# Start of a two-block transformer kernel: the S5 table work reordered among the modulation products, with other forms of its transposes and of one feature evacuation

## What was changed

The item "rows" comes behind the second modulation product. The table pieces move: VectorE's first `s5_drive` goes from behind product 0 to behind columns 0, and the last `s5_lags` and `s5_table_t` from behind the first `turn_quad` to behind columns 6, with what stands between moved to suit. `s5_natural` uses 64 matmuls of 128 columns in place of 256 of 64, and ScalarE evacuates each bank in four pieces of 64 partitions and not in one. The two sines of the rotary angles come ahead of the product loop on ScalarE, the squares of x one product later. `turn_parts` scales and shifts a bank by two operations of 128x512 and not by four of 128x128. Four of the first low parts come ahead of the first `turn_quad`, where it was two.

```diff
--- before.py
+++ after.py
@@ -368,7 +368,7 @@
             else:
                 n_cols += 1
                 m.read = ("cols_full", n_cols)
-        mod_items = [("mod", 0), ("rows",), ("mod", 1), ("cols", 0)]
+        mod_items = [("mod", 0), ("mod", 1), ("rows",), ("cols", 0)]
         for n in range(2, 8):
             mod_items += [("mod", n), ("cols", n - 1)]
         mod_items.append(("cols", 7))
@@ -1086,8 +1086,6 @@
                 if kind == "mod":
                     gemm(mods[n], lambda k, t: silu_c[:, k, :])
                 elif kind == "cols":
-                    if n == 0:
-                        pe.wait_ge(sem("consts"), 16 * CONSTS)
                     pe.wait_ge(sem("mod_chunk"), E.due("mod_chunk"))
                     bank = begin("dve_free")
                     for k in range(4):
@@ -1108,14 +1106,14 @@
 
             def s5_natural():
                 pe.wait_ge(sem("bc_in_td0_out"), 64)
-                by_group = ident[:, :].rearrange("p (r g) -> p g r", g=2)
                 for z in range(4):
-                    by_col = tb_nat[:, z].rearrange("g (p i) -> g i p" if z < 2 else "g (i p) -> g i p", i=16)
-                    for i0 in (0, 8):
+                    split = "g (p j x) -> g j x p" if z < 2 else "g (j x p) -> g j x p"
+                    by_row = tb_nat[:, z].rearrange(split, j=8, x=2)
+                    for j0 in (0, 4):
                         n, bank = tp_bank("act_tp")
-                        for i in range(8):
-                            for g in range(2):
-                                mm = pe.matmul(bank[64 * g:64 * g + 64, i * PAIRS:(i + 1) * PAIRS], by_col[:, i0 + i], by_group[:, g],
+                        for j in range(4):
+                            for x in range(2):
+                                mm = pe.matmul(bank[64 * x:64 * x + 64, j * P:(j + 1) * P], by_row[:, j0 + j, x], ident[:, :],
                                                start=True, stop=True)
                         to_act(n, mm)
 
@@ -1144,10 +1142,9 @@
                                 if n == 7 and z == 1 and x == 1:
                                     mm.then_inc(sem("tp_full"), E.up("tp_full"))
 
-            s5_pieces = {("mod", 0): [s5_natural], ("cols", 0): [lambda: s5_table_b(0)], ("cols", 1): [lambda: s5_table_t(0)],
-                         ("cols", 2): [lambda: s5_table_b(1)], ("cols", 3): [lambda: s5_table_t(1)],
-                         ("cols", 4): [lambda: s5_table_b(2)], ("cols", 5): [lambda: s5_table_t(2)],
-                         ("mod", 7): [lambda: s5_table_b(3)]}
+            s5_pieces = {("mod", 0): [s5_natural], ("cols", 1): [lambda: s5_table_b(0)], ("cols", 2): [lambda: s5_table_t(0)],
+                         ("cols", 3): [lambda: s5_table_b(1), lambda: s5_table_t(1)], ("cols", 4): [lambda: s5_table_b(2)],
+                         ("cols", 5): [lambda: s5_table_t(2), lambda: s5_table_b(3)], ("cols", 6): [lambda: s5_table_t(3)]}
             for item in mod_items:
                 project(item)
                 for piece in s5_pieces.get(item, ()):
@@ -1193,7 +1190,6 @@
                 if l == 0:
                     pe.wait_ge(sem("diag_ready"), E.due("diag_ready"))
                     turn_quad(0)
-                    s5_table_t(3)
 
                 def turn_rows(c, s):
                     if s < 3:
@@ -1866,6 +1862,9 @@
             f(s_lam[:, 3], s_lam[:, 3], ACT.Exp).then_inc(sem("act_step"), E.up())
             f(s_lam[:, 5], s_lam[:, 5], ACT.Sin).then_inc(sem("act_step"), E.up())
             f(s_lam[:, 6], s_lam[:, 6], ACT.Sin).then_inc(sem("s5_trig"), E.up("s5_trig"))
+            act.wait_ge(sem("trig_args"), E.due("trig_args"))
+            f(trig[:, 0, :], angle[:, 0, 0:48], ACT.Sin).then_inc(sem("act_step"), E.up())
+            f(trig[:, 1, :], angle[:, 1, 0:48], ACT.Sin).then_inc(sem("trig_ready"), E.up("trig_ready"))
 
             def keep_gate(m, l, c):
 
@@ -1893,6 +1892,8 @@
                         evac(mods[n], keep)
                     else:
                         keep(0, None, 0, take("gemm_full"))
+                        for s in range(mods[7].slots):
+                            round_hi(mods[7].q0 + s + RING)
                 elif kind == "cols":
                     nonlocal g_n
                     g_n += 1
@@ -1952,10 +1953,16 @@
 
             def s5_natural():
                 for z in range(4):
-                    dst = tb_raw[z // 2][:, z % 2].rearrange("p r i -> p i r")
-                    for i0 in (0, 8):
-                        bank = take_turn()[:, :].rearrange("p (i r) -> p i r", r=PAIRS)
-                        f(dst[:, i0:i0 + 8], bank, ACT.Copy, scale=-1.0 if z == 3 else 1.0).then_inc(sem("act_tp"), E.up("act_tp"))
+                    dst = tb_raw[z // 2][:, z % 2].rearrange("p r (j x) -> p x j r", x=2)
+                    for j0 in (0, 4):
+                        bank = take_turn()
+                        src = bank[:, :].rearrange("p (j r g) -> p g j r", j=4, g=2)
+                        for g in range(2):
+                            for x in range(2):
+                                last = g and x
+                                f(dst[64 * g:64 * g + 64, x, j0:j0 + 4], src[64 * x:64 * x + 64, g], ACT.Copy, scale=-1.0 if z == 3 else 1.0) \
+                                    .then_inc(sem("act_tp" if last else "act_step"), E.up("act_tp" if last else "act_step"))
+                act.wait_ge(sem("act_step"), E.cnt["act_step"])
                 act.wait_ge(E.last_sem(), E.last_count())
                 act.nop().then_inc(sem("raw_in"), E.count("raw_in"))
 
@@ -1981,18 +1988,8 @@
                 act.wait_ge(E.last_sem(), E.last_count())
                 f(stat2[:, 0:4], stat[:, 0:4], ACT.Sqrt, bias=eps[:, 0:1], scale=1.0 / D).then_inc(sem("sd_ready"), E.up("sd_ready"))
 
-            def trig_out():
-                act.wait_ge(sem("trig_args"), E.due("trig_args"))
-                f(trig[:, 0, :], angle[:, 0, 0:48], ACT.Sin).then_inc(sem("act_step"), E.up())
-                f(trig[:, 1, :], angle[:, 1, 0:48], ACT.Sin).then_inc(sem("trig_ready"), E.up("trig_ready"))
-
-            def first_his():
-                for u in range(4):
-                    round_hi(mods[7].q0 + u + RING)
-
-            s5_pieces = {("mod", 0): [s5_natural, trig_out, x_sums], ("mod", 1): [lambda: s5_table_b(0)],
-                         ("mod", 3): [lambda: s5_table_b(1)], ("mod", 5): [lambda: s5_table_b(2)],
-                         ("mod", 7): [lambda: s5_table_b(3), first_his]}
+            s5_pieces = {("mod", 0): [s5_natural], ("mod", 2): [x_sums, lambda: s5_table_b(0)],
+                         ("mod", 4): [lambda: s5_table_b(1)], ("mod", 5): [lambda: s5_table_b(2)], ("mod", 6): [lambda: s5_table_b(3)]}
             for item in mod_items:
                 project(item)
                 for piece in s5_pieces.get(item, ()):
@@ -2044,8 +2041,6 @@
                         f(d.hi, d.raw, ACT.Copy).then_inc(sem("hi_ready"), E.up("hi_ready"))
                 else:
                     hi_quad(0)
-                    for u in range(4, RING):
-                        round_hi(mods[7].q0 + u + RING)
 
                 def rows_hi(c, s):
                     if s < 3:
@@ -2553,10 +2548,15 @@
                     for t in range(first, tiles):
                         bank = turned()[:, :].rearrange("p (k t) -> p k t", t=P)
                         d = dst.at(k, 4, slice(t * P, (t + 1) * P))
-                        for j in range(4):
-                            name = "raw_ready" if j == 3 else "dve_step"
-                            ts(d.raw[:, j], bank[:, j], scale(t)[:, k + j:k + j + 1], shift(t)[:, k + j:k + j + 1], ALU.mult, ALU.add) \
-                                .then_inc(sem(name), E.up(name))
+                        if scale is None:
+                            dve.tensor_copy(d.raw, bank).then_inc(sem("raw_ready"), E.up("raw_ready"))
+                        else:
+                            tt(d.raw, bank, along(scale(t)[:, k:k + 4], P), ALU.mult) \
+                                .then_inc(sem("dve_step" if shift else "raw_ready"), E.up("dve_step" if shift else "raw_ready"))
+                        if shift is not None:
+                            dve.wait_ge(E.last_sem(), E.last_count())
+                            tt(d.raw, d.raw, along(shift(t)[:, k:k + 4], P), ALU.add) \
+                                .then_inc(sem("raw_ready"), E.up("raw_ready"))
                         todo.append((d, "feat_part" if t == tiles - 1 and not first else "dve_step"))
                         if len(todo) > 1:
                             take_rest(*todo[-2])
@@ -2922,13 +2922,13 @@
                 turn_skip(8)
                 dve.wait_ge(sem("trig_ready"), 1)
 
-            s5_pieces = {("mod", 0): [s5_first, lambda: s5_drive(0)], ("mod", 1): [lambda: s5_read(0)],
-                         ("cols", 0): [lambda: turn_skip(4), lambda: s5_drive(1)],
```

(16 more changed lines are left out.)

## The computation

```python
def modulation(cond, w_mod, b_mod):
    m = jax.nn.silu(cond) @ w_mod + b_mod        # per layer 2048 x 6144: shift, scale, gate
...
# s5_mixer: what the tables are built from
lam_bar = jnp.exp(lam * dt)
b_bar = ((lam_bar - 1.0) / lam)[..., None] * lax.complex(b_re, b_im)
c_mat = lax.complex(c_re, c_im)
...
# first_block, layer 0: h = (rms_norm(x, norm_w) * (1 + scale) + shift) @ w_in, for x and for ctx
```

## Baseline

| | before |
|---|---|
| time, median of 3 | 3978.54 us (3973.09 to 3984.96) |
| profiled execution | 3978.54 us, span 3976.8 us |
| TensorE / VectorE / ScalarE busy, whole span | 96% / 62% / 41% |
| first slices of 99.4 us, PE busy tenths | 6, 8, then 9 in nearly all of the 40 |
| 40 to 60 us: PE / DVE / ACT busy, GB/s | 17.64 / 19.32 / 13.89 of 20 us, 390 |
| 80 to 100 us | 12.34 / 8.75 / 1.09 of 20 us, 396 |
| 120 to 140 us | 13.82 / 18.68 / 7.93 of 20 us, 400 |
| 180 to 200 us | 20.00 / 14.91 / 5.83 of 20 us, 79 |
| VectorE, 128x512 from PSUM times a broadcast column (L2604) | mean 684 ns |
| VectorE, four 128x128 scale-and-shift of one bank (L2447) | 1.37 us |

### Profiler output for the unedited kernel

The page is one execution under the profiler, slowest core; times in us unless marked ns, Lnnn a source line. Parts: engine busy times, 40 slices in busy tenths (PEclk is TensorE's granted clock), DMA queues, the critical chain, the costliest instruction groups (busy, mean ns, idle before and its releaser), DMA issues. The chain is left out here.

```text
span 3976.8 us, 49649 instructions
## 1 busy us (share of the span) xinstructions
PE 3798.6 (96%) x19825; PEld 3037.0 (76%) x19825; DVE 2471.0 (62%) x3550; ACT 1646.8 (41%) x2274; POOL 151.8 (4%) x244
## 2 busy tenths in 40 slices
PE   6899999999999999989989999999988989999998
PEld 3688887787887887547778888888877878888887
DVE  6977786577776665765755544555595555544554
ACT  3322233424444443513455534544444455434543
POOL 2000000000000001022000000000000000000000
PEclk9999999999999999989999999999989999999999
DMA  9566564254863676234536666655634646656664
GB/s 376 218 201 202 185 196 158 80 182 151 275 195 103 206 232 197 94 112 145 187 124 186 184 194 190 183 188 190 216 136 149 206 128 186 187 193 187 184 201 159
DMA packets 352562, 722.13 MB, mean 182 GB/s; under 512 B 24064, under 2 KB 26436, under 8 KB 347488
## 3 DMA queue, kind: packets, MB, share of 16 engines
q1 hardware_dynamic: 331872, 637.74, 50.8%
q0 software_dynamic: 18784, 79.22, 5.7%
q10 hardware_dynamic: 1696, 2.26, 0.2%
HBM read 689.34 MB, written 26.37 MB: 180 GB/s over the span
## 5 line engine op out<-in xcount | busy, mean ns | idle before, releaser
L2498 DVE TENSOR_TENSOR ring_r<-ring,ring_r 128x1024 fp32r<-128x1024 f32 (+1 forms) x984 | 1188.3, 1218 | 1077.5 <-ACT ring_r L1672 1066.1
L1672 ACT ACTIVATE ring_r<-ring 128x1024 fp32r<-128x1024 f32 (+1 forms) x984 | 1028.6, 1054 | 1625.9 <-DMA ring<-in_w_in 408.0
L953 PE MATMUL acc<-ring_r,feat_hi 128*128 128x512 f32 x5120 | 1591.7, 392 | 14.8 <-DVE feat_lo L2547 8.1
L953 PEld LDWEIGHTS acc<-ring_r,feat_hi 128*128 128x128 f32 x5120 | 961.3, 189 | 219.8 <-issue 14.4
L953 PE MATMUL acc<-ring_r,feat_lo 128*128 128x512 f32 x2560 | 1001.5, 391 | 0.0
L953 PE MATMUL acc<-ring_r,hid_t_hi 128*128 128x512 f32 x2048 | 632.1, 390 | 0.0
L953 PEld LDWEIGHTS acc<-ring_r,feat_lo 128*128 128x128 f32 x2560 | 482.9, 189 | 101.3
L953 PEld LDWEIGHTS acc<-ring_r,hid_t_hi 128*128 128x128 f32 x2048 | 383.9, 188 | 79.3
L953 PE MATMUL acc<-ring_r,hid_t_lo 128*128 128x512 f32 x1024 | 398.9, 390 | 0.0
L953 PE MATMUL acc<-ring_r,feat_e_hi 128*128 128x512 f32 (+1 forms) x1088 | 329.3, 386 | 9.3 <-DVE feat_e_lo L3752 8.2
L953 PEld LDWEIGHTS acc<-ring_r,feat_e_hi 128*128 128x128 f32 x1088 | 202.6, 189 | 49.4 <-issue 9.7
(11 more groups left out here) (502 smaller groups left out, 3288.7 us busy)
## 6 DMA issues: line engine op xcount, KB each, us to landing
ring<-in_ffn_up SPq DMA_DIRECT2D x256, 512.0 KB, 3.7
ring<-in_ffn_down SPq DMA_DIRECT2D x256, 512.0 KB, 3.7
ring<-in_w_mod SPq DMA_DIRECT2D x192, 512.0 KB, 4.9
ring<-in_w_in SPq DMA_DIRECT2D x176, 512.0 KB, 4.0
ring<-in_w_out SPq DMA_DIRECT2D x64, 512.0 KB, 3.8
ring<-in_even_w_in SPq DMA_DIRECT2D x64, 512.0 KB, 4.4
ring<-in_xattn_wkv SPq DMA_DIRECT2D x32, 512.0 KB, 4.5
ring<-in_even_w_out SPq DMA_DIRECT2D x32, 512.0 KB, 4.2
```

What stands on the lines that cost most here:

```text
L953: mm = pe.matmul(bank[0:l.shape[-1], 0:width], l, r, start=(kk == 0 and j == 0), stop=(kk == g.kt - 1 and j == len(terms) - 1))
L1672: f(ring_r[:, slot, 0, 0:kt, 0:width], ring[:, slot, 1, 0:kt, 0:width], ACT.Copy) \
L2498: tt(lo, raw, hi, ALU.subtract).then_inc(sem("w_lo"), E.up("w_lo"))
```

## Measured

Slower: a run takes 0.59% more time than it did.

The changed kernel takes 4000.12 us (median; 3998.28 to 4006.6) where the kernel before takes 3976.32 us (3973.09 to 3984.96) beside it: 23.8 us more, ratio 1.0059, 95% interval 1.0044 to 1.0074, so 17.5 to 29.4 us. The profiled execution took 3994.04 us, span 3992.2 us.

The account below looks back on a forecast made before the run. The prediction took the first GEMM's start, waiting for VectorE's low part of the features, as the bound: 4 + 5.8 + 2 + 2.4 = 14, less 1 or 2, gives 12.5 us later, so 3991 us, 8 in 10 between 3979 and 4002.

Parts of the forecast that it names:

- the chain through VectorE: Before the first GEMM: its start waits for VectorE's low part of the features, so later VectorE work delays it.
- a shorter ScalarE stretch: Before the first GEMM: a shorter stretch of work on ScalarE takes 1 or 2 us off the sum of 14.
- The bound: TensorE is busy without gaps from about 148 us, so only the first GEMM's start counts and nothing is regained.
- the tail: Ahead of the first features: last lags 5.8 us, VectorE's wait for their table product 2, two more low parts 2.4.
- The late start: VectorE's tables start at 51 to 52 us, 15 us later, behind 32 ScalarE evacuations of 12 to 14 us.
- The absorption: VectorE's 12 us of idle time before the first GEMM absorb say 11 us of the late start, leaving 4.
- Two operations for four: Scale and shift of the features on VectorE: two wide operations cost the same as four narrow ones.
- The other side: Later table writes leave the DMA to w_mod, products end some 5 us sooner, GEMM starts at 143 us: 3974 us.

## Afterwards

### Why the prediction was right in direction and short in size

The prediction was slower by 12.5 us, 3991 us in a range of 3979 to 4002. Measured were 4000.12 us, 23.8 us more than the kernel before: in the range by 2 us only, with single executions up to 4006.6 us, so the width of the range helped. "Slower by over 0.3%" had been given one chance in two. The direction and the chain through VectorE hold. The start of the first GEMM, forecast 12.5 us later, came 19.75 us later, and three terms of the sum were off.

The main cause: the first GEMM starts at 167.61 us in place of 147.86, because work was moved ahead of the first features on two engines, and because the S5 tables start so late that VectorE's idle time cannot absorb it all. By the runs, the changed order with the operations of before costs 12.75 us (11.0 for the work moved ahead of the first features on both engines, 1.7 for tables that start behind columns 0), the new transposes of B and C 5.7, and the early sines and the two-operation features together 1.3. VectorE's own rows add up to the same start:

| term | predicted us | measured us |
|---|---|---|
| VectorE's table products start later (36.58 to 56.09) | 15 | 19.5 |
| idle time absorbed: start to end of the table products 98.6, now 87.2 | -11 | -11.4 |
| from there to the first features: 4.7, now 14.9 | 10.2 | 10.1 |
| first features to the GEMM: 7.9, now 9.4 | 0 | 1.5 |
| "a shorter ScalarE stretch" | -1 to -2 | none |
| sum | 12.5 | 19.7 |

**The bound was named rightly.** The prediction said that TensorE has no gaps after the first GEMM starts, so that only its start counts and nothing is regained. After the change TensorE waits once for 0.54 us between 168 and 440 us, and the last load of the first layer's input weights is issued 19.9 us later than before. In two of the runs some 3 us of the delay were gone by that load: with the tail and ScalarE's high parts put back the GEMM was 8.5 us late and the load 5.5, with the new transposes and early sines in the kernel before 19.5 and 16.7. Why stays open.

**The late start was mis-sized.** The prediction said that ScalarE would take 12 to 14 us for the 32 small evacuations from 36 us on, and that the tables would start at 51 to 52 us. They took 19.76 us and the tables started at 56.09 us. One evacuation of 64 partitions by 256 elements takes 594 ns, one of 128 by 512 in the old form 1061 ns. With half the elements in a partition it takes 0.56 of the time, so nothing is seen of a saving from half the partitions, and each bank now needs 4 x 256 elements of a partition in place of 512. Both forms write neighbouring elements 64 bytes apart by the kernel's access patterns; a plain 128x512 evacuation took 0.60 us beside them. That the scattered write is what makes them slow was not tested by itself. With the old transposes put back in the changed kernel the tables started at 49.70 us and the GEMM at 161.89 us, so this form is worth 5.7 us while the sines stand ahead of it. The Trainium skill, in "ScalarE: Activation LUTs", What ACT_TABLE_LOAD costs, gives 186 ns + 0.833 ns for each element of a partition for an ACTIVATE with immediate scale and bias; as an estimate by that page 32 of 256 elements would take 12.8 us. The trace agrees for the plain 128x512 evacuation (612 ns by the page, 600 measured) and not for the scattered one (399 against 594), and the measurement decides.

**The absorption was right, and it has a limit.** The prediction let VectorE's idle time take 11 us of the delay. Its table products, with what stands between them, took 11.4 us less; of this some 0.8 us is work that now stands ahead of them (VectorE was busy for 83.9 us of the stretch before and 83.1 us after). With only the tables moved behind columns 0 and the work in between moved to suit, the tables started 13.2 us later and the GEMM only 1.7 us later, at 149.58 us, and the time was the same (ratio 1.0004, 0.9993 to 1.0016). This slack is of one order of work only. With the new transposes and early sines put into the kernel before, in its old order, the tables started 19.4 us later and the GEMM 19.5 us later, at 167.40 us. There TensorE's first table transposes stand ahead of the third modulation product and waited 8.97 us for VectorE's late table products, the DMA engines moved only 235 GB/s from 60 to 80 us in place of 391, and VectorE's wait for columns came back with 9.19 us. The changed order has the first table transposes one product later, and there TensorE did not wait for them.

**The tail was right for VectorE and left out ScalarE.** The tail is the last lags, VectorE's wait for the table product that feeds them, and two more low parts of the first weights, all moved ahead of the first features. (Of each weight slot and each feature tile ScalarE makes a rounded high part and VectorE the low part.) It was sized at 10.2 us and measured 10.1. But with just this put back the GEMM started only 2.0 us sooner, at 165.63 us. The change also lets ScalarE round all eight first weight slots ahead of the first high part of the features, where it was four. The eighth slot arrives late, and with it ScalarE is busy until 161.5 us in the changed kernel; the prediction did not speak of this edit. In the changed kernel it shows as only 1.2 us of VectorE's wait, because VectorE is late as well. With both put back, four high parts ahead and four behind as before, the GEMM started at 156.32 us, 11.3 us sooner. The order as a whole, with the operations of before, made it 12.75 us late: 1.7 us for the late tables and 11.0 for the tail on both engines. The Trainium skill says in "TensorE: Matmul & The Clock Gate", section "Architectural detail: the array is 16× 32×32, not 1× 128×128", that ScalarE and VectorE work through a strict queue and that only TensorE pulls weight loads ahead. The trace agrees: with the tail put back the first scaled tile was ready at 148.81 us and its high part ran at 159.50 us, right behind the rounding of the eighth slot.

**Two operations for four were even, as forecast.** From one low part to the next, a tile takes 1.94 us with two of 128x512 (150.84 to 152.78 us, both tails put back) and 1.87 us with four of 128x128 (142.49 to 144.36 us before).

**The other side did not happen.** The prediction's strongest way to a faster kernel, 3974 us, was that later table writes would leave the DMA engines to the modulation weights, so that the products end some 5 us sooner. They did not end sooner: the last one's matmuls ran until 141.5 us, where before they ended at 131.2, since TensorE waited 11.03 us for the evacuation of B and C at the start and 5.96 us for VectorE's table products at 128 us.

What stays open: how the 11.0 us of the tail split between the lags, the low parts and the high parts when only one is moved. Moving the high parts alone back should give about 1.2 us, an estimate from VectorE's 1.20 us wait in the changed kernel. Open as well is what the early sines cost with the new transposes. With the old ones the sines and the two-operation features together made 1.3 us, the difference between 161.89 and 160.61 us. With the new ones they may matter more: ahead of the transposes the sines hold ScalarE until 35.2 us, waiting 12.9 us for the angles, where the kernel before evacuated its first bank at 25.72 us. From there 19.76 us of small evacuations would end at some 45.5 us, an estimate, ahead of columns 0. So the 5.7 us may need both edits together; no run has the new transposes without the early sines.

### What to carry to other kernels

Find the one event behind which the bottleneck engine has no gaps, and ask for every moved piece on each engine's own list whether it stands ahead of that event. Where two engines feed it, each can hide the other: undoing the late work of VectorE alone gave 2.0 us, of both 11.3 us. Idle time of the engine in the chain absorbs a late start once (11 us here) and only if the order keeps the bottleneck's other feeds going (nothing in the old order), and pieces that wait for a load belong behind those whose data is at hand.

### What the hardware showed that was not expected

An evacuation of 64 partitions by 256 scattered elements on ScalarE took 594 ns against 1061 ns for 128 by 512, so four quarter-size pieces cost 2.2 times the one whole. TensorE starts the first GEMM at the lower of its two clock levels: in the changed kernel, after 8.53 us without work, the granted clock from 167.7 to 170.3 us was 0.50 of full and a pair of matmuls took 1.06 us, where 0.62 us is the pace from 173 us on. In the kernel before it was the same, 0.53 from 148 to 151.5 us after a wait of 2.74 us, so the clock adds nothing to the loss.
